# A decoder layer on eight cores: u's first weight tile multiplied by scale quarters, three gate groups multiplied ahead of the shift, later loads for gate and spatial work

## What was changed

The first tile of u (groups 8 to 11) is now also multiplied in four parts, in the same quarters as q; its ten half results of each quarter are summed in SBUF, the first of g 8 to 11 by VectorE. The loads follow in the order q quarter, next scale tile, u quarter. The first three gate groups have a tile of their own (gaA, 384 columns) and are multiplied before the shift; their product is kept in bf16 (`raw`), gets its shift term from ScalarE and is gated from there. The shift tiles are used later, the gate rows of w_ada and the work on the spatial weights move to later groups, and vs1 and vs0 are loaded ahead of g0. The attention steps are spaced evenly, 0.722 group apart, from group 23.5 on. Buffers have moved to make room (`late`, `raw`, `acc`).

```diff
-Q0, U0, K0, V0, V1, GA0, VS0, GS0, OUT0 = 0, 8, 16, 17, 18, 19, 27, 35, 43
+Q0, U0, U4, K0, V0, V1, GA0, GB0, GC0, VS0, GS0, OUT0 = 0, 8, 12, 16, 17, 18, 19, 22, 25, 27, 35, 43
 NU = 32
...
-SHIFT_AT = {11: 4, 13: 5, 16: 6}
-GATE_AT = {23: 0, 28: 1, 30: 2, 33: 3}
+SHIFT_AT = {13: 4, 16: 5, 20: 6}
+GATE_AT = {28: 0, 30: 1, 31: 2, 34: 3}
 
...
+W_AT, WT_AT, R_AT = 32, 33, 37
 
...
+PARTS = [(j, g) for j in range(3) for g in (0, 2, 1, 3, 4, 5, 6, 7, 8, 9, 10, 11)]
+PARTS += [(3, g) for g in (2, 3, 0, 4, 5, 1, 6, 7, 8, 9, 10, 11)]
 SUMS = [(j, g) for j, g in PARTS if g >= 2]
 
...
 
-STEP_POS = [(int(20.5 + 0.7 * k), int((20.5 + 0.7 * k) % 1 * 16)) for k in range(10)]
-STEP_POS += [(VS0 + k, 15) for k in range(8)]
-STEP_POS += [(int(35.8 + 0.78 * k), int((35.8 + 0.78 * k) % 1 * 16)) for k in range(10)]
-STEP_POS += [(OUT0 + k, 15) for k in range(7)]
+STEP_POS = [(int(23.5 + 0.722 * k), int((23.5 + 0.722 * k) % 1 * 16)) for k in range(27)]
+STEP_POS += [(OUT0 + k, 15) for k in range(8)]
+
+
+
+GA_DONE = {GB0: 2, GB0 + 1: 4, GB0 + 2: 6, GC0: 7, GC0 + 1: 8}
+GA_NEED = (3, 5, 6, 8)
 
...
+def by_act(j, g):
+
+    return j == 0 and g < U0
+
+
 def alike(i):
 
-    return sum((SUMS[k][0] == 0) == (SUMS[i][0] == 0) for k in range(i))
+    return sum(by_act(*SUMS[k]) == by_act(*SUMS[i]) for k in range(i))
+
+
+def summed(j, g):
+
+    return 2 * alike(SUMS.index((j, g))) + 2
...
+    acc += [part(aT_a, 16384 + 4096 * i, [T], F32) for i in range(4)]
     kdup_a = arena("kdupa", 4608)
     kdup = part(kdup_a, 0, [2, TH], BF16)
     V = own("V", [9, 128], BF16)
-    R = own("R", [8, 128], F32)
...
+    R_a = arena("R", 4096)
+    R = part(R_a, 0, [8, 128], F32)
+    late_a = arena("late", 13408)
+    WT = part(late_a, 0, [8, 128], BF16)
+    P = part(late_a, 2048, [3, 4, 132], BF16)
+    PTc = part(late_a, 5216, [2, 4, 128], BF16)
+    PTp = part(late_a, 7264, [2, 4, 128], BF16)
+    ring += [part(late_a, 0, [16, 384], BF16)]
     mrow_a = arena("mrow", 4096)
     modrow = part(mrow_a, 0, [2, 512], F32)
-    tnh_a = arena("tnha", 4096)
...
-    xh = [part(kdup_a, 0, [1024], F32), part(att_a, 0, [1024], F32)]
-    xnh, sqh = part(tnh_a, 0, [2048], BF16), part(att_a, 4096, [1024], BF16)
+    tnh = part(late_a, 9312, [1024], F32)
+    raw_a = arena("raw", 2048)
+    raw = [part(R_a, 0, [T], BF16), part(R_a, 2048, [T], BF16), part(raw_a, 0, [T], BF16)]
...
-    tiles = [("sc0", 1, ()), ("q", 0, ()), ("sc1", 3, ()),
-             ("sc2", 1, ((pe_ada, 1),)), ("sc3", 5, ((act_sq, 8),)), ("u0", 4, XD),
-             ("u1", 3, ((pe_ada, 2),)), ("sh0", 1, ((pe_ada, 3),)), ("sh1", 5, ((pe_ada, 4),)),
-             ("kv", 6, ((dve_sp, 36),)), ("sh2", 1, ((pe_ada, 5),)), ("sh3", 5, ((pe_ada, 6),)),
-             ("ga0", 1, ((pe_ada, 7),)), ("ga1", 5, ((pe_ada, 8),)), ("g0", 0, ((pe_ada, 10),)),
-             ("vs0", 3, ((pe_ada, 12),)), ("vs1", 2, ((pe_ada, 10),)), ("g1", 1, ((pe_g, done(GA0 + 3)),)),
-             ("g2", 0, ((pe_ada, 14),)), ("gs0", 1, ((pe_ada, 15),)), ("g3", 0, ((pe_ada, 16),)),
-             ("gs1", 0, ((pe_ada, 17),)), ("w0", 3, ((pe_g, done(GS0 - 1)),)), ("w1", 2, ((pe_g, done(GS0 - 1)),)),
+    tiles = [("sc0", 1, ()), ("q", 0, ()), ("sc1", 3, ()), ("u0", 4, XD),
+             ("sc2", 1, ((pe_ada, 1),)), ("sc3", 5, ((act_sq, 8),)),
+             ("u1", 3, ((pe_ada, 2),)), ("sh0", 1, ((pe_ada, 3),)), ("kv", 6, ((dve_sp, summed(3, 7)),)),
+             ("sh1", 5, ((pe_ada, 4),)), ("gaA", 7, ((dve_ev, 9), (act_hq, 2))), ("sh2", 1, ((pe_ada, 5),)),
+             ("sh3", 5, ((pe_ada, 6),)), ("gaB", 1, ((pe_ada, 7),)), ("gaC", 5, ((pe_ada, 8),)),
+             ("vs1", 2, ((pe_ada, 10),)), ("vs0", 3, ((pe_ada, 12),)), ("g0", 0, ((pe_ada, 10),)),
+             ("g1", 1, ((pe_g, done(GC0 - 1)),)),
+             ("g2", 0, ((pe_ada, 15),)), ("gs0", 1, ((pe_ada, 16),)), ("g3", 0, ((pe_ada, 17),)),
+             ("gs1", 0, ((pe_ada, 18),)), ("w0", 3, ((pe_g, done(GS0 - 1)),)), ("w1", 2, ((pe_g, done(GS0 - 1)),)),
              ("w2", 1, ((pe_g, done(GS0 + 3)),)), ("w3", 0, ((pe_g, done(OUT0 - 1)),))]
-    QUARTERED = ("q", "u0", "ga0")
+    QUARTERED = ("q", "u0", "gaB")
+    COLS = {"kv": 256, "gaA": 384, "gaB": 384, "gaC": 256}
     d_quarter = {name: [sem("d_%s_%d" % (name, j)) for j in range(4)] for name in QUARTERED}
     tile_at = {}
-    uses = [0] * 7
+    uses = [0] * 8
     for name, slot, free in tiles:
         if name not in QUARTERED:
...
+                    e.wait_ge(pe_g, done(VS0 + 1))
+                    e.dma_start(out=Wnat, in_=sw_d.rearrange("g t s -> t g s")).then_inc(d_w, 16)
+                if t == 3:
+                    e.wait_ge(dve_w, 8)
+                    e.dma_start(out=rsum_d, in_=rsw).then_inc(d_rs, 16)
                     e.wait_ge(d_rs, 16)
                     e.dma_start(out=rsb.rearrange("p a b -> p (a b)"), in_=rsum_d.rearrange("t g -> (t g)").partition_broadcast(128)).then_inc(d_cst, 16)
                     e.wait_ge(pe_w, 1)
                     e.dma_start(out=sbb, in_=sb_d.partition_broadcast(128)).then_inc(d_cst, 16)
                 e.wait_ge(act_mr, GTM + t + 1)
                 e.dma_start(out=gsum_d[:, sl(t, 512)], in_=modrow[0:128:32, t % 2]).then_inc(d_gr[t % 2], 16)
+            e.wait_ge(dve_r, 8)
             e.wait_ge(d_gs, 64)
             e.dma_start(out=gate_bc, in_=gsum_d[0].partition_broadcast(128)).then_inc(d_gb, 16)
...
 
-            for j in range(2, 4):
-                load("sc%d" % j)
-                load_quarter("q", j)
             for j in range(4):
+                if j >= 1:
+                    load_quarter("q", j)
+                if j in (1, 2):
+                    load("sc%d" % (j + 1))
...
             for j in range(4):
-                load_quarter("ga0", j)
-            for name in ("ga1", "g0", "vs0", "vs1", "g1"):
+                load_quarter("gaB", j)
+            for name in ("gaC", "vs1", "vs0", "g0", "g1"):
                 load(name)
-            load("g2")
             for b in range(NB):
                 e.wait_ge(dve_ag, b + 1)
...
                 if b == 1:
+                    load("g2")
...
+                if b == 3:
                     load("gs0")
-                if b == 3:
+                if b == 4:
                     load("g3")
-                if b == 6:
+                if b == 7:
                     gate_sum(0)
-                if b == 7:
                     gate_sum(1)
                     load("gs1")
...
             for j in range(1, 4):
-                if j == 1:
-                    for g in range(2, 6):
-                        first_part(g)
                 mod_row(j, SC0 + j + 1, bank(6))
-                if j == 1:
-                    first_part(6)
                 scale(j)
-                if j == 1:
-                    first_part(7)
             e.wait_ge(pe_g, done(0))
+            e.wait_ge(dve_sp, summed(3, 3))
             copy(qT[:, 0], pair(0), 0.125).then_inc(act_q, 1)
             e.wait_ge(d_h, 32)
             for i in range(2):
                 if i == 1:
...
+                    copy(raw[g - GA0], pair(pr(g))).then_inc(act_ra, 1)
             mod_row(SHM, SH0 + 4, bank(6))
             for c in range(2, 16, 3):
                 add_shift(c)
-            mod_row(COM, CO0 + 5, bank(4))
+            mod_row(COM, CO0 + 6, bank(4))
+            for c in range(3):
+                e.wait_ge(dve_cb, 4)
+                e.wait_ge(*((dve_ra, 1) if c == 1 else (act_ra, c // 2 + 1)))
+                e.activation(out=raw[c], in_=raw[c], func=AF.Identity, bias=gb[:, c:c + 1]).then_inc(act_z, 1)
 
             def exps(i):
...
-            for g in range(GA0, OUT0):
+            for g in range(GB0, OUT0):
+                if g < GB0 + 3:
+                    c = g - GB0
+                    e.wait_ge(act_z, c + 1)
+                    e.wait_ge(dve_ga, tan)
+                    e.activation(out=tnh, in_=raw[c], func=AF.Tanh, scale=0.5).then_inc(act_t, 1)
+                    tan += 1
                 for k in steps(g, False):
...
+                    if j == 3:
+                        e.wait_ge(dve_sp, 2 * alike(SUMS.index((j, g))) + h)
                     a = acc[g - 2][:, sl(h, 512)]
-                    stt(qT[:, g, sl(h, 512)] if j == 3 else a, bank(sum_bank(2 * SUMS.index((j, g)) + h)), 0.125, a, ALU.mult,
+                    out = a if j < 3 else (qT[:, g, sl(h, 512)] if g < U0 else aT[:, g, sl(h, 512)])
+                    stt(out, bank(sum_bank(2 * SUMS.index((j, g)) + h)), 0.125 if g < U0 else 1.0, a, ALU.mult,
                         ALU.add).then_inc(dve_sp, 1)
 
+            def first_part(g):
+                for h in range(2):
+                    e.wait_ge(pe_sp, 2 * SUMS.index((0, g)) + h + 1)
+                    cp(acc[g - 2][:, sl(h, 512)], bank(sum_bank(2 * SUMS.index((0, g)) + h))).then_inc(dve_sp, 1)
+
             scale(0)
-            scale(1)
+            for g in range(8, 12):
+                first_part(g)
+                if g == 9:
+                    scale(1)
```

(138 more changed lines are left out.)

65 lines of the change are left out of this document (30 added, 35 removed).

## The computation

```python
mod = silu(c) @ w_ada + b_ada                      # 2048 -> 3 x 2048
shift, scale, gate = split(mod, 3)
h = rms_norm(x, norm_g) * (1 + scale) + shift
z = h @ w_in                                       # 2048 -> 5376
q, k, v, g_attn, u, v_s, g_sgu = split(z)          # 1024 128 128 1024 1024 1024 1024
attn = sliding_window_sink_attention(q, k, v, sinks) * silu(g_attn)
sgu = u * (tril(w_s) @ layer_norm(v_s) + b_s) * silu(g_sgu)   # in chunks of 128
y = concat(attn, sgu) @ w_out
out = rms_norm(x + gate * y, final_g)
```

## The kernel as it stood

| what | value |
|---|---|
| time, median of 3 runs | 551.05 us (550.79 to 602.64) |
| time of the profiled execution | 550.63 us |
| its span on the slowest core | 548.7 us (cores: 540.8 to 548.7) |
| TensorE busy with matmuls | 486.3 us (89%) |
| VectorE, ScalarE, GpSimd busy | 279.3, 188.2, 133.3 us |
| granted TensorE clock, 280 to 300 us | 0.91 |
| granted TensorE clock, 60 to 280 us | 1.00 |
| chain that ended last | TensorE 72%, DMA 12%, VectorE 6% |
| DMA | 86.18 MB moved, 132.74 MB read from HBM |

### Profiler output for the unedited kernel

The page is one execution under the profiler, slowest core; times in us unless marked ns, Lnnn a source line. Parts: engine busy times, 40 slices in busy tenths (PEclk is TensorE's granted clock), DMA queues, the critical chain, the costliest instruction groups (busy, mean ns, idle before and its releaser), DMA issues.

```text
span 548.7 us, 9113 instructions; the slowest of 8 cores (540.8 to 548.7 us)
## 1 busy us (share of the span) xinstructions
PE 486.3 (89%) x2935; PEld 233.8 (43%) x2935; DVE 279.3 (51%) x551; ACT 188.2 (34%) x539; POOL 133.3 (24%) x150
## 2 busy tenths in 40 slices
PE   0445898789989999999988999999999999999993
PEld 0334344334444485444433444444444444444442
DVE  1243135452102036575664766767667847855544
ACT  3663331030000024466542334355454444121122
POOL 5113200001000023000000110302002626866664
PEclk9999999999999999999998999999999999999997
DMA  7999999999999999999999964098997940643414
GB/s 206 253 274 168 156 163 157 161 190 159 159 169 151 159 163 157 167 160 161 178 170 129 132 112 71 3 154 136 164 177 176 194 155 29 250 183 153 154 78 155
DMA packets 56158, 86.18 MB, mean 157 GB/s; under 512 B 1664, under 2 KB 45856, under 8 KB 52912
## 3 DMA queue, kind: packets, MB, share of 16 engines
q0 software_dynamic: 49840, 55.61, 71.0%
q1 hardware_dynamic: 5968, 29.41, 15.9%
q10 hardware_dynamic: 304, 0.57, 0.3%
HBM read 132.74 MB, written 8.46 MB: 257 GB/s over the span
## 4 chain that ended last, share of the span: by engine, by line
PE 72%; DMA 12%; DVE 6%; issue 3%; ACT 3%; another core or an unknown queue 2%; POOL 1%; DVEq 0%; POOLq 0%; ACTq 0%; SPq 0%
PE pp L991 70%; DMA ring<-w_ada 6%; DMA aT<-x 6%; PE pp L1101 2%; ACT atta L629 1%; DVE tnha L695 1%; ACT vn L545 1%; DVE aT L692 1%; ACT tnha L657 1%; DVE pp L822 1%; DVE sb_nmax L830 1%; DVE hTa L686 0%; POOL aT L492 0%; PE pp L1040 0%
## 5 line engine op out<-in xcount | busy, mean ns | idle before, releaser
L991 PE MATMUL pp<-hTa,ring 128*128 128x512 bf16 x768 | 172.6, 381 | 5.1 <-DVE hTa L692 2.8
L991 PEld LDWEIGHTS pp<-hTa,ring 128*128 128x128 bf16 x768 | 74.3, 99 | 94.2 <-issue 12.0
L991 PE MATMUL pp<-ring,aT 128*128 128x512 bf16 (+1 forms) x528 | 113.3, 373 | 0.6 <-POOL aT L492 0.6
L991 PEld LDWEIGHTS pp<-ring,aT 128*128 128x128 bf16 x528 | 50.8, 98 | 57.3 <-issue 2.2
L620 ACT ACTIVATE atta<-atta,sb_rden 128x128 bf16<-128x128 bf16 x128 | 40.9, 391 | 92.0 <-DVE sb_rden L837 92.0
L991 PE MATMUL pp<-ring,hTa 128*128 128x512 bf16 x256 | 58.8, 387 | 1.6 <-DMA ring<-w_in 1.6
L518 POOL TENSOR_TENSOR hTa<-hTa 128x512 f32<-128x512 f32 x31 | 53.4, 1738 | 14.5 <-DVE hTa L686 14.5
L629 ACT ACTIVATE atta<-pp,sb_nmax 128x129 bf16<-128x129 f32 x128 | 45.5, 371 | 29.2 <-DVE sb_nmax L830 29.2
L1040 PE MATMUL pp<-sb_ident,aT 128*128 128x128 bf16 x128 | 14.9, 309 | 33.8 <-DVE aT L692 33.8
L673 ACT ACTIVATE cacta<-hTa 128x512 bf16<-128x512 f32 (+1 forms) x32 | 20.0, 625 | 61.1 <-POOL hTa L518 60.6
L991 PEld LDWEIGHTS pp<-ring,hTa 128*128 128x128 bf16 x256 | 24.9, 100 | 32.2 <-issue 5.5
(11 more groups left out here) (150 smaller groups left out, 543.9 us busy)
## 6 DMA issues: line engine op xcount, KB each, us to landing
ring<-w_ada POOLq DMA_DIRECT2D x9, 2048.0 KB, 43.1
ring<-w_in POOLq DMA_DIRECT2D x5, 2048.0 KB, 54.0
aT<-x SPq DMA_DIRECT2D x8, 1024.0 KB, 10.4
ring<-w_out POOLq DMA_DIRECT2D x4, 2048.0 KB, 26.9
hTa<-x SPq DMA_DIRECT2D x8, 1024.0 KB, 5.3
y<-hTa SPq DMA_DIRECT2D x7, 1024.0 KB, 4.3
vn<-w_ada POOLq DMA_DIRECT2D x3, 2048.0 KB, 51.3
ring<-w_in POOLq DMA_DIRECT2D x4, 1024.0 KB, 53.2
```

What stands on the lines that cost most here:

```text
L991: return e.matmul(out, lhsT=lhs, rhs=rhs, start=start, stop=stop)
```

## On the chip

The edit cost 2.9% of the run time.

The changed kernel takes 566.18 us (median of 4 runs, 565.37 to 566.98); the kernel before took 550.92 us beside it. The ratio is 1.029 with a 95% interval of 1.0256 to 1.0323: slower, outside the range that was given. One of the four runs of the kernel before, 602.64 us, was disturbed and is left out of the ratio.

What follows compares the result with a forecast made beforehand. Between 86 and 300 us the kernel was taken to alternate between nearly full TensorE and its waits for weight tiles; 551 - 5.1 - 1.7 - 3.9 - 1.8 + 1 + 2 + 4 = 545.5 us, range 538 to 553 us.

Steps and rivals of the forecast that it cites:

- the waits for weight tiles up to 160 us: TensorE's waits near 105 and 113 us (5.1 us) and near 157 us (1.7 us) were to go.
- the waits near 280 and 295 us: Waits at 279.8 and 294.5 us were to end with spatial tiles requested earlier, gaining 3.9 us.
- a drop of the clock with them: Granted clock of 0.91 between 280 and 300 us, said to follow those waits; its removal was to gain 1.8 us.
- One more row of matmuls for the corrected groups: Extra TensorE work for the corrected groups, counted as a cost of 1 us.
- 2 us of waiting for the last shift tile: New TensorE wait, estimated at 2 us, because the last shift tile now stands closer to its load.
- 4 us for the denser attention: Spatial groups: VectorE full at 8.0 us against some 8.3 us of TensorE; steps landing at statistics delay scores, costing 4 us.
- The case named for the other side: Eleven steps in spatial groups cost each 1.5 to 2 us, clock falls with pauses: about 558 us; slower had chance 0.05.

## Afterwards

### Why the prediction was wrong

The changed kernel took 566.18 us where 545.5 us had been forecast, against 550.92 us before. The main cause of the slowdown is that TensorE waits for single results of VectorE and ScalarE in the stretch from the shift rows to the output (200 to 440 us). The change starts the attention three groups later and spaces its steps evenly, so that eleven instead of eight fall into the spatial groups, where VectorE has the statistics and the normalization too, and it puts the work on the spatial weights into the same stretch. TensorE, on a typical core, waited 3.0 us there and now waits 20.6 us, and its granted clock falls behind the waits.

Two runs show it from both sides. With nothing but the even spacing put into the kernel before, that kernel took 558.63 us against 547.12 us: 11.5 us. With the work on the spatial weights moved back to earlier groups and nothing else, the changed kernel took 559.03 us instead of 566.16 us: 7.1 us of its loss of 17.0 us on that chip. The two numbers are not to be added, as the late work costs more beside dense steps: with the steps of the spatial groups put back at the group ends and the spatial work left late, the wait of 2.84 us for the transposes of the spatial weights was gone as well, and of 4.3 us behind the work on R 1.99 were left. (R is the bias term of the spatial mixing, eight operations and 2.9 us of VectorE.)

Point by point:

- **That the waits for weight tiles up to 160 us go (6.8 us).** The mechanism was right: the quarters of parts run without a wait for a tile, and at the shift rows core 4 was 6.3 us ahead, and the median core 5.2. That the size fits is in part luck. The 6.8 us were read on the slowest core; core 4 had waited 2.81 us, nothing and 0.26 us at the three places, but also 0.66 and 1.65 us at two others near 85 and 92 us, and had a clock of 0.91 from 100 to 120 us. All of these went.
- **That the waits near 280 and 295 us go, and a drop of the clock with them (5.7 us).** The waits went, but they had been there in this size on the slowest core alone: core 4 waited for no tile between 200 and 440 us and had the full clock, so a typical core had nothing to win. And a wait for the last gate tile of w_ada came near 350 us, 3.5 us on the slowest core. With the attention steps of the spatial groups put back at their group ends it was 8.9 us on a typical core, as TensorE was sooner there: the tile is requested after group 31, its arrival sets a floor, and the prediction had no term for it.
- **One more row of matmuls for the corrected groups (1 us).** Right: it took 0.8 us at full clock.
- **2 us of waiting for the last shift tile.** The size was near, the cause another. The load was in time; TensorE waited 1.75 us for ScalarE, where the finished shift row stood behind the copy of a gate group, and a clock of 0.76 between 220 and 230 us followed. With the copy of the row put first and nothing else the kernel took 560.53 us, 1.0236 times the kernel before instead of 1.029, and beside the early spatial work the same edit gave 3.2 us.
- **4 us for the denser attention.** This step failed, by its size. For a spatial group the prediction set 8.0 us of VectorE's work against 8.3 us of TensorE's and read it as just enough. But the 8.0 us were an average over the group, with steps at whatever place, and TensorE needs single results at single times: the scores buffer before the next step, a bank before a gate row. The spacing alone, put into the kernel before, cost 11.5 us, and in its spatial groups 14.2 us on core 4, of which three more steps with about 1 us of TensorE's own work each make up 3. On the changed kernel, with the steps back at the group ends, TensorE came from the shift rows to the row of matmuls on the last gate tile in 114.8 us instead of 128.3, some 4 of these 13.5 us being the own work of steps moved behind it.
- **No term at all for the spatial weights and R.** This step was left out, and was worth 7.1 us. The diff moved the masking and row sums of the spatial weights (1.9 us of VectorE) from group 22 to group 32, into the groups that the prediction had called full, and R (2.9 us) from 27 to 37. TensorE waited 2.84 us behind the first and about 4.3 us behind the second.
- **The clock.** The sum counted it only as a gain of 1.8 us. The mean fell from 0.99 to 0.975. On core 4 all 20 us windows from 200 to 400 us had been at 1.00; five of the ten are now between 0.88 and 0.95 and one at 0.98.
- **The case named for the other side (eleven steps in the spatial groups, 1.5 to 2 us lost in each, the clock falling with the pauses, 558 us, a chance of 0.05 for slower).** This is the mechanism that came, and the chance was too low for it. The spatial groups of core 4 last 78.2 us instead of 66.6, which is 1.45 us each. The other 8 us of the result lie outside this case: the spatial gate groups alone took 9.4 us more (77.1 instead of 67.7).

How R reaches TensorE can be read in the changed kernel's timeline (slowest core), VectorE and ScalarE in turn:
```profile
376.98 1.22 DVE L740 SCALAR_TENSOR_TENSOR late<-late,pp 128x1024 f32<-128x1024 f32 x1 [1.74 <-ACT late L702]
...
382.33 2.88 DVE L740 SCALAR_TENSOR_TENSOR R<-gatea,sb_cst 128x128 f32<-128x128 f32 x8
...
385.31 1.06 ACT L566 ACTIVATE R<-R 128x1024 f32<-128x1024 f32 x1 [2.17 <-DVE R L740]
386.27 1.01 ACT L702 ACTIVATE late<-pp 128x1024 f32<-128x1024 f32 x1
387.38 1.22 DVE L740 SCALAR_TENSOR_TENSOR late<-late,pp 128x1024 f32<-128x1024 f32 x1 [2.17 <-ACT late L702]
388.71 1.28 DVE L740 SCALAR_TENSOR_TENSOR aT<-aT,sb_ub,late 128x1024 bf16<-128x1024 bf16 x1
...
392.38 0.42 DVE L731 TENSOR_TENSOR late<-pp,sb_mjp 128x512 bf16<-128x512 bf16 x1
...
393.06 0.64 PE L1055 MATMUL pp<-late,sb_V 128*64 128x256 bf16 x4 [4.25 <-DVE late L731]
```
R takes 2.9 us of VectorE, then ScalarE copies it (1.1 us) ahead of the tanh, and VectorE waits 2.17 us for that tanh. From the start of R to the product of the group 5.05 us pass. In the group before, without R, VectorE waited 1.74 us for the tanh, so R puts the chain back by an estimated 3.3 us (5.05 less 1.74), more than its own 2.9, and the attention step behind it is what TensorE waits for. The Trainium skill says in "PSUM — Partial Sum Buffer", section "Engine vs sequencer instructions", that the queues of ScalarE, VectorE and GpSimd are strict first-in, first-out; the trace agrees, as VectorE sits idle for 2.17 us while an attention step stands behind the product, though TensorE had finished the scores for it before 384 us.

What stays open: with the spatial work early and the shift row first, the changed kernel is still at 1.0133 times the kernel before (555.86 against 549.19 us). The waits near 250 us (2.7 and 0.7 us), the small ones in the spatial groups and two for gate tiles of w_ada (2.2 and 2.35 us) are in its trace. That the even spacing holds most of it is likely by the 11.5 us that it cost alone, but no run shows a faster changed kernel without it: where the steps of the spatial groups were put back there, TensorE was sooner, but the wait for the gate tile, a clock of 0.74 from 340 to 360 us and an output stage that is 8 us longer with three more steps took the gain, and the kernel took 569.78 us. Moving the gating of the early groups, in two ways, gained nothing (566.47 us alone; 558.5 instead of 555.86 us beside the other two).

### What to carry to other kernels

When TensorE is given work from a later stage to fill a pause, the small jobs of the other engines that had been hidden beside that stage have fewer groups to hide in: count VectorE's work for each group after the change, side jobs and all, and place each where a group has room. Here an average of 96% (8.0 us of VectorE in 8.3 us of TensorE) was already a loss, as TensorE needed single results in between. Before a wait is removed, look for what lies just behind it; here a tile requested late was such a floor. Look at a typical core as well as the slowest one before a wait is counted as a gain. And where one engine's queue holds a result that TensorE needs at once and a copy that is not yet needed, the result goes first: that exchange of two lines gave 3.2 us.

### What the runs showed of the hardware

- Short waits cost more than themselves. In the changed kernel, waits of 1.75 and 0.85 us with 1.3 us of tiny matmuls between them were followed by a granted clock of 0.76 over 10 us, a mixture of 2.4 and 1.2 GHz; with the first wait gone and the second left, it was 1.00 (all on core 4). The Trainium skill tells of this in "TensorE: Matmul & The Clock Gate", section "HAM oscillation — how this bites in real kernels", for waits of some 3 to 5 us for a load: they throttle the array, and the next piece of work starts at the low clock. Here shorter waits, close together, were followed by the same.
- Not every wait did so: that of 0.84 us before the shift rows left the clock at 1.00 in the kernel before and in the kernel with the shift row copied first.
- GpSimd's part of the normalization, two operations on 128x1 of 0.19 and 0.56 us, keeps VectorE idle for 1.15 to 1.18 us each time, in every kernel of this case.
